# Attention steps in groups of two key tiles, and rope by halves from two PSUM banks, in a two-layer decoder trunk

**Profile.** One profiled execution on the slowest core, in us unless ns is written; L12 is line 12 of the kernel. 1 busy time (PEld: TensorE's weight loads), 2 busy tenths in 40 slices (PEclk: granted clock), 3 DMA queues, 4 the chain that ended last, 5 costly groups with the idle time before them and its releaser, 6 DMA issues.

```text
span 3174.2 us, 40055 instructions; the slowest of 8 cores (3157.9 to 3174.2 us)
## 1 busy us (share of the span) xinstructions
PE 2955.5 (93%) x15216; PEld 1277.7 (40%) x15216; DVE 1728.3 (54%) x2683; ACT 1399.3 (44%) x1890; POOL 391.8 (12%) x710
## 2 busy tenths in 40 slices
PE   7999898978899989999888999989999999999997
PEld 2444333433334433433322444534444445544443
DVE  2115898448889987922388413562127414675116
ACT  3111366644466666657666414751110215763114
POOL 0000033111111211200110001210010001110000
PEclk9999999999999999999999999999999999999999
DMA  7458643565533325452554644644368844557333
GB/s 137 80 101 172 143 72 75 122 121 151 122 60 73 68 44 89 82 111 71 128 122 106 132 82 81 146 88 83 74 139 184 178 74 100 156 146 150 71 66 83
DMA packets 166414, 339.97 MB, mean 107 GB/s; under 512 B 55120, under 2 KB 77392, under 8 KB 166224
## 3 DMA queue, kind: packets, MB, share of 16 engines
q0 software_dynamic: 55168, 189.36, 35.8%
q1 hardware_dynamic: 111056, 148.05, 15.6%
HBM read 463.78 MB, written 62.91 MB: 166 GB/s over the span
## 4 chain that ended last, share of the span: by engine, by line
PE 74%; DVE 11%; ACT 7%; issue 4%; DMA 3%; POOL 0%; SPq 0%; DVEq 0%; ACTq 0%; POOLq 0%
PE pp L1244 74%; DVE hn L1658 3%; ACT eX L1498 2%; DVE I L1658 1%; DVE mk L1663 1%; DMA QA<-fm_s 1%; DVE t L1655 1%; ACT eO L1498 1%; DVE ptmp L1655 1%; DVE act L1655 1%; ACT L1498 1%; ACT rdo L1498 1%; DMA vO<-vs 1%; DVE stg L1756 1%; DMA h<-xT 1%
## 5 line engine op out<-in xcount | busy, mean ns | idle before, releaser
L1244 PE MATMUL pp<-hn,w 128*128 128x512 bf16 x7232 | 1644.0, 383 | 57.5 <-DVE hn L1658 25.8
L1244 PEld LDWEIGHTS pp<-hn,w 128*128 128x128 bf16 x7232 | 694.6, 98 | 948.6 <-issue 76.0
L1244 PE MATMUL pp<-act,w 128*128 128x512 bf16 x2816 | 656.9, 381 | 12.9 <-DVE h L1658 6.7
L1655 DVE TENSOR_TENSOR act<-sg,pp 128x512 bf16<-128x512 f32 x352 | 240.0, 685 | 642.7 <-PE pp L1244 625.3
L1498 ACT ACTIVATE sg<-pp 128x512 f32<-128x512 f32 x416 | 247.2, 596 | 731.6 <-PE pp L1244 725.2
L1244 PEld LDWEIGHTS pp<-act,w 128*128 128x128 bf16 x2816 | 254.2, 98 | 339.4 <-issue 51.4
L1498 ACT ACTIVATE eX<-pp 128x1024 bf16<-128x1024 f32 (+1 forms) x270 | 254.4, 966 | 187.0 <-PE pp L1244 185.9
L1498 ACT ACTIVATE sq<-h 128x1024 bf16<-128x1024 f32 x144 | 151.6, 1056 | 405.4 <-DVE h L1658 229.8
L1658 DVE SCALAR_TENSOR_TENSOR hn<-h,gsb,rstd 128x512 bf16<-128x512 f32 x256 | 174.7, 745 | 78.6 <-ACT rstd L1498 78.6
L1658 DVE SCALAR_TENSOR_TENSOR h<-pp,h 128x512 f32<-128x512 f32 x128 | 88.1, 689 | 220.5 <-PE pp L1244 219.3
L1658 DVE SCALAR_TENSOR_TENSOR I<-rb,WI,I 128x512 f32<-128x512 f32 (+3 forms) x280 | 187.8, 671 | 21.8 <-ACT rb L1498 14.4
(11 more groups left out here) (115 smaller groups left out, 2271.7 us busy)
## 6 DMA issues: line engine op xcount, KB each, us to landing
w<-ffn_a_wg POOLq DMA_DIRECT2D x44, 512.0 KB, 7.0
w<-ffn_a_wu POOLq DMA_DIRECT2D x44, 512.0 KB, 8.6
w<-ffn_b_wg POOLq DMA_DIRECT2D x44, 512.0 KB, 6.5
w<-ffn_b_wu POOLq DMA_DIRECT2D x44, 512.0 KB, 8.6
w<-ffn_a_wd POOLq DMA_DIRECT2D x32, 512.0 KB, 7.5
hs<-h SPq DMA_DIRECT2D x32, 512.0 KB, 5.3
h<-hs SPq DMA_DIRECT2D x32, 512.0 KB, 7.7
w<-ffn_b_wd POOLq DMA_DIRECT2D x32, 512.0 KB, 7.1
```

The source lines that it names most:

```text
L1244: return pe.op(eng.matmul(out, lhsT=lhsT, rhs=rhs, start=start, stop=stop))
L1655: return dve.op(eng.tensor_tensor(out=out, in0=a, in1=b, op=op))
```

**Starting point.**

| what | value |
|---|---|
| TensorE busy | 2955.5 us (93%), 15216 matmuls |
| VectorE busy | 1728.3 us (54%) |
| ScalarE busy | 1399.3 us (44%) |
| chain that ended last | PE 74%, DVE 11%, ACT 7%, issue 4%, DMA 3% |
| 50:100 us, dense gate steps | PE busy 50.00 with 233 matmuls |
| 700:750 us, rope with top-k attention, first half | PE busy 28.47, DVE 29.74, granted clock 0.80 |
| 750:800 us, the same | PE busy 45.87, DVE 49.70, granted clock 1.00 |
| 1550:1600 us, rope with top-k attention, second half | PE busy 38.36, DVE 20.83, granted clock 0.93 |
| 1650:1700 us, the same | PE busy 45.17, DVE 44.51, granted clock 1.00 |
| 1700:1750 us, the same | PE busy 41.84, DVE 43.42, granted clock 1.00 |
| 2000:2050 us, down with dilated windows, first half | PE busy 49.83, ACT 37.87 |
| 2700:2750 us, the same, second half | PE busy 46.81, ACT 37.83 |

**Reference program.**

```python
D_MODEL, BATCH, SEQ, DEPTH, D_FF, PLE_DIM = 1024, 8, 2048, 2, 2816, 256
def reference(x, p, ...):
    h = x                                             # (8, 2048, 1024) float32
    for i in range(DEPTH):
        h = h + 0.5 * swiglu(rms_norm(h, norm_ffn_a[i]), ...)      # silu(h@wg)*(h@wu) @ wd
        hn = rms_norm(h, norm_mix[i])
        # i == 0, even_mixer: 8 heads whose queries attend to their 256 best keys by an indexer
        #   (dsa_attention, one shared k and v) beside 4 heads of differential attention
        # i == 1, odd_mixer: 16 heads, softmax mixture of three dilated causal windows
        #   (128, 1), (512, 4), (2048, 16)
        h = h + (even_mixer if i % 2 == 0 else odd_mixer)(hn, ...)
        h = h + 0.5 * swiglu(rms_norm(h, norm_ffn_b[i]), ...)
        h = h + sigmoid(rms_norm(h, norm_ple[i]) @ ple_gate[i]) * (p[i] @ ple_proj[i])
    return rms_norm(h, final_norm)

def apply_rope(x, cos, sin):                          # of q, k and the indexer's q, k
    x1, x2 = split(x, 2)
    return concat([x1 * c - x2 * s, x2 * c + x1 * s])

def dilated_mixture(q, k, v):
    outs, lses = [dilated_branch(q, k, v, w, d) for w, d in C_PATTERNS]
    return sum(softmax(lses) * outs)
```

**Modification.**

- Top-k and dilated attention are walked in groups (`bursts`): up to four value steps, then two score steps; before, one score step at a time (`delayed`, `paired`). A score tile lands in banks 4 and 5 or, every other time, in 0 and 1 (top-k) or 2 and 3 (dilated); before, always in 4 and 5. The dilated accumulators are always banks 6 and 7, and the ring of exponentials has 7 buffers instead of 5.
- Rope steps take one bank for parts 0 and 1 and another for parts 2 and 3, and VectorE multiplies each half with the cosine and the sine table as soon as it is done; before, one pair of banks for the four parts, and then both products. While top-k attention runs, dense steps have banks 2 and 3 instead of 0 to 3.
- The load of the top-k queries (`QL`) is issued ahead of the eight value steps instead of behind them. The load of a rope weight tile waits until the tile three before it is begun.
- In the first half of the odd layer the value steps (`VO`) are dealt between the rope steps, as in the second half already.
- In three gate stages the first two gate steps of the first chunk run side by side: for each of the eight slices of `hn`, the matmuls of all four banks (`entry`).

```diff
@@ -20,12 +20,11 @@
 NEG = -1.0e30
 NSLOT = 8
 ITERS = 15
-NEX = 5
+NEX = 7
 NEXB = 6
 NEXA = 7
-LAG = 2
-BEHIND = 3
-PAUSE = 3
+BEHIND = 4
+PAUSE = 1
 
...
@@ -160,8 +159,8 @@
     a, b = 2 * h, 2 * h + 1
     yield ("RT", 0, h)
     yield ("VM", 0, h)
+    yield from first
     yield from even_values(h, a)
-    yield from first
     yield from late
     for n, s in rope_items(0, h):
         yield s
@@ -189,27 +188,6 @@
 def first_norm(c):
     for k2 in range(4):
         yield ("SQ", 0, c, k2)
-
-
-def odd_values(h, c):
-    for g in range(2):
...
 
 
 def odd_rows_values(h, late, spill):
@@ -225,7 +203,7 @@
         yield from spill.get(n, ())
         if s[0] == "J" and s[5] == 3:
             items += 1
-            want = 8 + (len(halves) - 8) * items // 16
+            want = 8 + (len(halves) - 8) * items // 16 // 2 * 2
             yield from halves[done:want]
             done = want
 
@@ -260,55 +238,34 @@
                 yield ("TP", i, g)
 
 
-def paired(segs, rest=True):
...
+def bursts(segs, behind, pause, room):
 
     flat_e = [s for seg in segs for s in seg[0]]
     flat_v = [(s, s == seg[1][0], seg[2] if s == seg[1][-1] else []) for seg in segs for s in seg[1]]
     due = []
-    n = done = held = 0
+    n = done = held = turn = 0
     while done < len(flat_v):
         group = []
-        while done < len(flat_v) and len(group) < 2:
+        count = 0
+        while done < len(flat_v) and count < 4:
             s, first, ends = flat_v[done]
-            if first and done and held < pause and n < len(flat_e) and n - done < NEXA - 1:
+            if first and done and (held < 1 or (held < pause and n < len(flat_e) and n + 2 - done <= room)):
                 held += 1
                 break
-            if min(n, len(flat_e)) - done < (behind if n < len(flat_e) else 1):
+            if n < len(flat_e) and n - done < behind:
                 break
             held = 0
             group.append(s)
-            due += [(n + k, x) for k, x in ends]
+            due += [(turn + k, x) for k, x in ends]
             done += 1
+            count += 1
         due.sort(key=lambda x: x[0])
-        while due and due[0][0] <= n:
+        while due and due[0][0] <= turn:
             group.append(due.pop(0)[1])
-        if n < len(flat_e):
-            group.append(flat_e[n])
-        n += 1
+        if n + 2 - done <= room:
+            group += flat_e[n:n + 2]
+            n = min(n + 2, len(flat_e))
+        turn += 1
         yield group
     for _, s in due:
         yield [s]
@@ -349,7 +306,7 @@
         segs.append(([("AE", i, j) for j in range(i + 1)], [("AV", i, j) for j in range(i + 1)],
                      [(0, ("AF", i)), (1, ("AG", i)), (2, ("AH", i))]))
     ahead = 2 if h else 4
-    for g in delayed(segs, BEHIND, PAUSE):
+    for g in bursts(segs, BEHIND, PAUSE, NEXA):
         out = []
         for s in g:
             out.append(s)
@@ -365,7 +322,7 @@
             ke = [("RE", hp, c, b) for b in range(c, -1, -1)] + [("UE", hp, c, u) for u in range(2)]
             kv = [("RV", hp, c, b) for b in range(c, -1, -1)] + [("UV", hp, c, u) for u in range(2)]
             segs.append((ke, kv, [(0, ("UF", hp, c)), (1, ("UG", hp, c)), (2, ("UH", hp, c))]))
-    for g in paired(segs, False):
+    for g in bursts(segs, 4, 1, NEX):
         out = []
         for s in g:
             out.append(s)
@@ -470,18 +427,19 @@
     yield ("BL", 0, 0)
     yield ("BL", 0, 1)
     yield from dealt(down_steps(0, 0, 1, 1), diff_groups(0), 16)
-    yield ("RING", (0, 1, 2, 3))
+    yield ("RING", (2, 3))
     yield from spread(even_proj(1, late_norm(1, 1), joined(quarters(("HL", 0, 0), 9, 18, 27, 36), {40: [("IL", 1)]},
                                                             quarters(("HL", 1, 0), 45, 54, 63, 72), {58: [("MBL", 0)]}), [("QL", 0)]), topk_groups(0), 0.2, 0.96)
+    yield ("RING", (0, 1, 2, 3))
     yield from weave(chain(wout_steps(0, 0, 2), gate_steps(0, 1, 0, late_norm(2, 0)), down_steps(0, 1, 0, 3),
                            ple_steps(0, 0, 4, late_norm(3, 0)), gate_steps(1, 0, 0, late_norm(4, 0))), search_steps(1))
     yield ("RING", (2,), 1)
     yield ("BL", 1, 0)
     yield ("BL", 1, 1)
     yield from dealt(down_steps(1, 0, 0, 5), diff_groups(1), 16)
-    yield ("RING", (0, 1, 2, 3))
-    yield from spread(odd_proj(0, late_norm(5, 0), joined(quarters(("HL", 2, 0), 9, 18, 27, 36), quarters(("HL", 3, 0), 45, 54, 58, 63),
-                                                           {"end": [("MBL", 1)]})), topk_groups(1), 0.05, 0.97)
+    yield ("RING", (2, 3))
+    yield from spread(odd_rows_values(0, late_norm(5, 0), joined(quarters(("HL", 2, 0), 9, 18, 27, 36), quarters(("HL", 3, 0), 45, 54, 58, 63),
+                                                           {40: [("MBL", 1)]})), topk_groups(1), 0.05, 0.97)
     yield ALL
     yield from wout_steps(0, 1, 2)
     yield ("OL", 0, 0)
@@ -493,7 +451,6 @@
     yield from ple_steps(0, 1, 4, late_norm(3, 1))
     yield from within(gate_steps(1, 0, 1, late_norm(4, 1)), {12: [("MOL", 0)]})
     yield from down_steps(1, 0, 1, 5)
-    yield ("RING", (6, 7), None, (0, 2, 4))
     yield from odd_rows_values(1, late_norm(5, 1), joined(quarters(("HL", 0, 1), 9, 18, 27, 36), quarters(("HL", 1, 1), 45, 54, 58, 63)))
     yield ALL
     yield ("OL", 1, 0)
...
@@ -635,17 +591,20 @@
 
 def with_weights(base):
 
-    tiles, final = [], {}
+    tiles, begin, final = [], {}, {}
     for n, s in enumerate(base):
         for t in weight_tiles(s):
             if t not in final:
                 tiles.append(t)
+                begin[t] = n
             final[t] = n
     after = {}
     pos = -1
     for k, t in enumerate(tiles):
         if k >= NSLOT:
             pos = max(pos, final[tiles[k - NSLOT]])
+        if t[0] == "j" and t[3] > 2:
+            pos = max(pos, begin[t[:3] + (t[3] - 3,)])
         after.setdefault(pos, []).append(("W", k, t))
     out = []
     for n, s in enumerate(base):
@@ -668,7 +627,6 @@
         if k == "RING":
             A.ring = s[1]
             A.norm = s[2] if len(s) > 2 else None
-            A.rows = s[3] if len(s) > 3 else [b for b in A.ring if b % 2 == 0]
         elif k == "W":
             A.at[("wfree",) + s[2]] = slot_use.get(s[1] % NSLOT, 0)
             A.up(f"w{s[1] % NSLOT}", s[2], by=16)
@@ -785,17 +743,14 @@
             A.h[c, d] = ("res", A.now("res"))
         elif k == "J":
             l, h, m, c, part = s[1:]
-            if part == 0:
-                p = A.next("pair", A.rows)
-                A.take(s, p, p + 1)
-            A.bank[s] = A.bank[s[:5] + (0,)]
+            if part % 2 == 0:
+                A.take(s, A.main())
+            A.bank[s] = A.bank[s[:5] + (part - part % 2,)]
             A.at[("hn",) + s] = A.hn[c % 2]
             A.hnfree[c % 2] = A.up("mm", s)
-            if part == 3:
-                n = A.up("t2", s)
-                A.up("t1", s)
-                for b in A.bank[s]:
-                    A.give(b, ("t2", n))
+            if part % 2:
+                name = "t2" if part == 3 else "t1"
+                A.give(A.bank[s][0], (name, A.up(name, s)))
         elif k == "JA":
             n = A.up("rp", s)
             x = (n - 1) // 2 % 2
@@ -901,7 +856,7 @@
             A.at[("ebuf",) + s] = n % ring
             A.at[("efree",) + s] = A.at["ev", before[n - ring]] if n >= ring else A.now("ev")
             before.append(({"BE": "BN", "AE": "AV", "RE": "RV", "UE": "UV"}[k],) + s[1:])
-            b = 4 if k != "BE" or s[3] % 2 == 0 else 0
+            b = 4 if (s[3] if k == "BE" else n) % 2 == 0 else 2 if k in ("RE", "UE") else 0
             A.take(s, b, b + 1)
             A.up("se", s)
             n = A.up("ex", s)
@@ -924,9 +879,8 @@
             A.up("ev", s)
         elif k in ("RV", "UV"):
             if k == "RV" and s[3] == s[2]:
-                p = A.next("odd", (6, 2))
-                A.take(s, p, p + 1)
-                A.at[("acc",) + s[1:3]] = p
+                A.take(s, 6, 7)
+                A.at[("acc",) + s[1:3]] = 6
             A.up("ev", s)
         elif k == "AF":
             A.mark(s, "ev")
@@ -986,6 +940,18 @@
     return A
 
 
+FROM_ROWS = ((0, 0, 1), (1, 0, 0), (1, 0, 1))
+
+
+def entry_groups(order):
+
+    groups = {}
+    for s in order:
+        if s[0] == "G" and s[4] < 2 and s[5] % 2 == 0 and s[1:4] in FROM_ROWS:
+            groups.setdefault(("G",) + s[1:4], []).append(s)
+    return {g[0]: g for g in groups.values()}, {s for g in groups.values() for s in g[1:]}
+
+
 class Lane:
 
 
@@ -1185,7 +1151,7 @@
         qO = [tile("qO", [128, 1024], BF16, 150 + 18 * i) for i in range(2)]
         vO = [tile("vO", [128, NTB, 192], BF16, 152 + 18 * i) for i in range(2)]
         v4 = [tile("v4", [128, 4, 4, 192], BF16, 158 + 18 * i) for i in range(2)]
-        eO = [tile("eO", [128, 2, 512], BF16, 182 + 2 * i) for i in range(NEX)]
+        eO = [tile("eO", [128, 2, 512], BF16, o) for o in (182, 184, 186, 188, 190, 196, 198)]
```

(55 more changed lines are left out.)

**Estimate beforehand.** TensorE was taken to bound the kernel, busy for 2955.5 of 3174.2 us. The terms 24 + 9 + 4 + 14 + 8 - 12 = 47 us took about 3178 us to 3131 us, with a range of 3090 to 3180 us.

**Effect.** Run time went down by 0.78%.

The kernel became a little faster: the ratio to the kernel before is 0.9922, with a 95% interval of 0.9893 to 0.995, so about 25 us of 3180 us (16 to 34). The median before is 3210.73 us over its four timed executions (3179.7 to 3536.61 us; the 3240.76 us given ahead is one of them and not their median); the median after is 3155.53 us and the profiled execution took 3151.27 us (before: 3175.74 us). The forecast was 47 us and a time of 3131 us. A few executions of either kernel ran in the chip's slower state and pull the medians up; the ratio leaves them out.

The account below looks back on a forecast made before the run.

Parts of the forecast that it names:

- A second pair of score banks takes away most of the waits on the exponentials, 24 us: Attention score steps: two bank pairs take away most of the waits, 22.6 us for eX and 9.5 us for eO, about 24 us.
- Two banks instead of four beside top-k attention cost some 12 us on t: Rope steps beside top-k attention: VectorE's read stands behind two masks at a time; the 11.1 us on t grow by some 12 us.
- The slow case named beside it: Two top-k stages: if each of 68 rope halves waits for one more 1.2 us product, 82 us lost, time about 3205 us.
- An earlier load of the top-k queries is worth 9 us: Query load, stopping TensorE for 19.4 us, issued 11 us behind the rope tables: moving up to them gains about 9 us.
- Groups of two save a switch of 0.1 us each, 14 us: Score steps cost about 0.1 us beyond their columns; half of 136 top-k and 144 dilated steps lose it, about 14 us.
- Value steps between the rope steps, 8 us: Values between rope steps give TensorE work in a stage where VectorE is busy 44.51 of 50 us: about 8 us.
- Side-by-side gates hide part of the wait on hn, 4 us: Gate steps: running side by side hides part of TensorE's 40.4 us wait on hn, perhaps 4 us.

**Why the prediction missed the size of the gain.**

The main cause: the top-k stages took two of the four banks of the rope steps to give score tiles a second pair, and TensorE's wait on the rope products rose from 11.1 to 42.7 us, 31.6 us where 12 us had been allowed. With top-k attention put back as it was, one score tile at a time in one pair of banks and the rope steps over four banks, that wait was 4.5 us and the kernel ran at 0.9902 of before (0.9883 to 0.9922) against 0.9922 (0.9893 to 0.995) with the new top-k part: the new part won nothing. The gain of about 25 us comes from elsewhere, above all from the dilated windows of the second half, whose stage fell from 174.4 to 157.1 us; with the dilated windows alone put back as they were, 9 us of gain were left (ratio 0.9973).

The wait on t on the slowest core by stage (us in total, times, longest). First rope stage with top-k, before and after, then the second, before and after:

```profile
PE pp L1244 <- DVE t L1655: 5.7, 4, 2.8
PE pp L1210 <- DVE t L1646: 23.9, 18, 4.7
PE pp L1244 <- DVE t L1655: 3.3, 1, 3.3
PE pp L1210 <- DVE t L1646: 12.3, 9, 4.5
```

So in the two stages that lost banks it grew from 9.0 to 36.2 us, and with top-k attention as before it was nothing there. The other 6.5 us lie in the first rope stage, whose banks did not change. A lower clock is not what ate the gain: the granted clock over the first of these stages was 0.93 in both kernels on their slowest cores and 0.95 with top-k attention as before.

How two banks cost this can be read at the start of the first top-k stage after the change (start us, us, engine, operation, idle before it and what ended it):

```profile
701.29 3.62 PE L1210 MATMUL pp<-hn,w 128*128 128x512 bf16 x16
...
702.93 5.39 DVE L1649 SCALAR_TENSOR_TENSOR hn<-h,gsb,rstd 128x512 bf16<-128x512 f32 x8 [14.41 <-ACT rstd L1489]
708.23 2.35 DVE L1646 TENSOR_TENSOR t<-pp,rope 128x1024 f32<-128x1024 f32 x2
709.60 6.07 PE L1210 MATMUL pp<-hn,w 128*128 128x512 bf16 x16 [4.70 <-DVE t L1646]
```

TensorE fills its two banks in 3.62 us, then VectorE norms the second chunk for 5.39 us before it turns to the first rope product, and TensorE stands for 4.70 us. Two more banks would have held another 3.4 us of matmuls. A second stall of this kind, 4.46 us, stands behind the norm in the second top-k stage. These two are 9.2 of the 36.2 us. The other 25 waits, some 1.1 us each, come from shorter work in front of a product. It is the copies, two masks and the rope sums that stand there:

```profile
732.18 2.36 DVE L1646 TENSOR_TENSOR eX<-eX,mT 128x1024 bf16<-128x1024 bf16 x2
...
734.46 1.28 DVE L1746 TENSOR_TENSOR stg<-t,t 128x512 bf16<-128x512 f32 x2
735.77 2.35 DVE L1646 TENSOR_TENSOR t<-pp,rope 128x1024 f32<-128x1024 f32 x2
...
737.05 1.89 PE L1210 MATMUL pp<-hn,w 128*128 128x512 bf16 x4 [4.25 <-DVE t L1646]
```

From the end of one product to the start of the next VectorE is away for 4.9 us here. TensorE waits on t 32 times in all, instead of 7.

Step by step:

- *A second pair of score banks takes away most of the waits on the exponentials, 24 us.* Right, and a little small: the waits on eX (top-k) and eO (dilated) fell from 32.1 us together to 3.4 us.
- *Two banks instead of four beside top-k attention cost some 12 us on t.* This is the step that failed, by its size: 31.6 us, 27.2 us of them in the two stages with two banks. It was sized by one rope half, 1.7 us to fill a bank and 1.2 us to read it, with two masks as all that stands in front. What counted was all the work that VectorE does between two products: 4.9 us of copies, masks and sums in the second stall shown, and twice 5.39 us for a norm, against the 3.4 us that two banks hold. The slow case named beside it, 82 us for one more product of 1.2 us per rope half, has the right resource and another wait: 27 waits in these stages, not 68, and behind other work than a product. Its terms add up to 3201 us, not 3205.
- *The accumulators* were put at nothing in the sum, without a reason; their waits went from 1.0 to 14.8 us. The first value step of a query tile waits for the copy of the sums before it: 10.6 us on ra, and 4.2 us on tot since the dilated accumulators lost their second pair of banks. With that pair gone and the tiles walked one at a time, the wait on tot was 69.7 us, the granted clock in the down stage of the second half was 0.89 instead of 1.00, and the kernel took 3255.7 us.
- *An earlier load of the top-k queries is worth 9 us.* The stall of 12.7 to 19.4 us (cores 0 to 5) is gone, but the early issue alone does not do it: put into the kernel before by itself, it left a stall of 9.9 to 15.4 us, and the stage gained 2.4 us (cores 0 to 3). What else helped is not isolated; the change also holds back the rope weight loads that ran beside it, and the load then lands in 20 to 26 us instead of 28 to 34 us. The Trainium skill says in "DMA: Bandwidth & Descriptors" (Issuing engines are not separate DMA queues) that transfers begun by different engines run on the same 16 DMA engines and interleave. The landing times fit that, but no run held back the weight loads alone. With four rope banks the whole stage fell to 125.7 us; with two it stayed at 139.1 us.
- *Groups of two save a switch of 0.1 us each, 14 us.* The mechanism is right and the size was small: TensorE's busy time fell by 21.4 us for the same matmuls. The top-k score matmuls went from 53.4 to 42.7 us and the smaller group of dilated ones from 44.9 to 38.1 us; the dense matmuls between them and the value matmuls also lost time, which had not been counted. When a wait parted the two tiles (groups kept, one pair of score banks) the top-k ones were back at 53.6 us. The Trainium skill, in "TensorEngine Tiling (Array Packing)" (Key Properties), says that a change of the tiling mode drains TensorE. The trace agrees: 64-row matmuls stand between 128-row ones, and 0.32 us pass for 0.21 us of columns; that the drain is the whole of the difference, no run here shows.
- *In the dilated stage these gains should have come in both halves.* In the second, read from the busy times of each engine in that stretch on the slowest core (before, then after), TensorE's busy time fell from 161.54 to 150.40 us and its idle time from 13.0 to 6.6 us:

```profile
2641.90:2816.40 174.50, 161.54 (x1581) 89.89 (x1582) 104.39 (x148) 125.82 (x146) 31.09 (x30) 1.00 0.51 128
```

```profile
2634.80:2791.80 157.00, 150.40 (x1580) 90.24 (x1581) 107.11 (x148) 121.08 (x146) 30.11 (x30) 1.00 0.57 144
```

  In the first it came to nothing in the median (134.3 to 133.9 us; busy time 3.5 us less, idle time 4.3 us more), because TensorE now waits 2.0 to 10.0 us per core for the load of the dilated queries, `qO<-qk_s`: a head pair has 7 tiles there instead of 11, and faster groups leave its load less time.
- *Value steps between the rope steps, 8 us.* Not measured alone. With top-k attention as before, the second top-k stage took 195.6 us against 198.2 us, so this and the rope halves together gave 2.6 us.
- *Side-by-side gates hide part of the wait on hn, 4 us.* The wait on the normed activations, hn, fell by 7.1 us over the span, but not all of it is kept. With the gates one after the other again, gates and down of the odd layer in the second half went from 237.0 to 241.9 us, 2.5 us of it by the wait. The rest is busy time and goes with TensorE's clock, which fell to half for 6.8 us at the start of those gates, where the matmuls came one at a time, and stayed full side by side (0.98 and 1.00 over the gates). The gates with the second search went from 182.3 to 179.3 us. In the latter the four gate banks are the whole ring, and the joint start waits for the last of them, which a step of the per-layer gate still holds:

```profile
1196.10 8.63 PE L1210 MATMUL pp<-hn,w 128*128 128x512 bf16 x32 [3.65 <-DVE ptmp L1646]
```

Put together on the slowest cores: 28.7 us of waits on the exponentials, 19.4 us on the queries, 7.1 us on hn and 21.4 us of busy time were gained, and 31.6 us on t, 13.8 us on the accumulators and 7.0 us on the dilated queries were lost, which leaves 24.2 of the 24.5 us measured. Against the forecast the gains that have a row came out 25.6 us larger (76.6 for 51 us), the 8 us for the value steps have no row here, and the losses came out 40.4 us larger (52.4 for 12 us). So the total came within 23 us of the forecast in part by luck: errors of both signs cancelled.

Summed by stage (medians over the cores): dilated windows 17.3 us, gates and down of the odd layer 4.9 us, the second top-k stage 6.5 us (3.9 us of it from the new top-k part, which loses 13.4 us in the first), the first 1.6 us, against 2.4 us lost in the gates behind the first top-k stage and 2.4 us in the odd rope stage, whose cause is open.

**What to carry to other kernels.**

When PSUM banks move from one user to another, size the loss by all the work that the emptying engine does between two reads, and by its longest piece, not by the mean of one read: two banks hold 3.4 us of rope matmuls here, and the emptying engine is away for 4.9 and 5.4 us in the stalls shown. Group matmuls that use part of the array's rows, since each visit between full ones costs beyond its columns, but only with a bank for each tile of the group; and when a stage gets faster, look which load and which accumulator was only just in time. A joint start of several outputs pays where their banks are already free. And look at the granted clock of a stage before a difference in busy time is given to the instructions: stretches with many short waits came with half clock here.

**What the runs showed that was not expected.**

- A load issued earlier into a busy stretch does not land as much earlier: 8 to 14 us gained at the issue, 28 to 34 us to land instead of 21 to 28 us, and 2.4 us kept by the stage.
- An accumulator without a second pair of banks costs little with groups of two (tot 4.2 us) and 69.7 us with single tiles. The single tiles also cost clock: in the down stage of the second half TensorE was busy for 179.0 us at a granted clock of 0.89 and for 148.0 us at 1.00, with the same 1572 matmuls.
- About half of the 4.9 us that the side-by-side gates gained went with the clock: 0.98 with the gates apart, on all cores, and 1.00 side by side.
- The grouping of 64-row matmuls also shortens what stands around them. The dilated score matmuls of both sizes fell from 66.8 to 57.8 us of busy time, the dilated value matmuls, whose columns did not change, from 102.0 to 93.2 us. The value steps stand together too, up to four of them, so what each of the two groupings gives is open.
